# Hybrid decoder layer on eight cores: token pieces loaded two at a time, and weight pairs from chunk 4 instead of chunk 12

### What does this kernel compute?

```python
h = rms_norm(x, norm1_g)
proj = jnp.einsum('bsd,de->bse', h, w_in)          # 2048 -> D_IN
# conv mixer, attention and gated DeltaNet on columns of proj
mix = jnp.concatenate([yc, ya, yg], axis=-1)
x = x + jnp.einsum('bse,ed->bsd', mix, w_out)
h2 = rms_norm(x, norm2_g)
hid = jnp.square(jax.nn.relu(jnp.einsum('bsd,df->bsf', h2, w_up)))
return x + jnp.einsum('bsf,fd->bsd', hid, w_down)  # d_ff = 8192
```

### Which lines change?

Token pieces 2 to 7 come as three transfers of 512 KB (pieces 2 and 3, 4 and 5, 6 and 7), each issued ahead of the even chunk. Pieces 0 and 1 still come singly; piece 1 is now read as the second half of a row of twice the length. Weight chunks are loaded in pairs of 1 MB from chunk 4 on (4 and 5, 6 and 7, 8 and 9, 10 and 11) where they came singly up to chunk 11. The weights lie in HBM in the order of the loads. ScalarE waits for the transfer that holds its piece.

```diff
--- before.py
+++ after.py
@@ -43,7 +43,7 @@
 RING, LATE, HI, WORK = 24, 8, 6, 10
 FIRST_RING = 20
 WARM = 20
-FIRST_PAIR, LAST_PAIRS = 12, 6
+FIRST_PAIR, LAST_PAIRS = 4, 6
 
 
 def loads_of(chunks):
@@ -92,7 +92,7 @@
 
 
 def build(nc, x_first, x_t, x_own, mask, cols, w_kv, weights, out, HA, DA, HG, DG):
-    D = KPC * P * (x_t.shape[0] + 1)
+    D = 2 * KPC * P * x_t.shape[0]
     MT = S // P
     KT = D // P
     CPB = KT // KPC
@@ -102,7 +102,7 @@
     LOAD_OF = {c: u for u, cs in enumerate(LOADS) for c in cs}
 
     AHEAD = 3
-    assert x_t.shape[2] == KPC * S and D == 2048 and MT == 2 and 2 * OWN == P
+    assert x_t.shape[2] == 2 * KPC * S and D == 2048 and MT == 2 and 2 * OWN == P
 
     KV = 2
     assert DG == P and 2 * DA == P and HG == 8 and HA == 8 and HA * DA == NB and OWN == DA
@@ -516,9 +516,10 @@
             for c in range(CHUNKS):
                 if c == 0:
                     sp.dma_start(lead[:, 0:KT + KPC * S], x_first).then_inc(xt_loaded[0], 16)
-                elif c < CPB:
-                    sp.dma_start(buf[c // 2][:, c % 2 * KPC * S:(c % 2 + 1) * KPC * S], x_t[c - 1]).then_inc(
-                        xt_loaded[c], 16)
+                elif c == 1:
+                    sp.dma_start(buf[0][:, KPC * S:2 * KPC * S], x_t[0][:, KPC * S:2 * KPC * S]).then_inc(xt_loaded[1], 16)
+                elif c < CPB and c % 2 == 0:
+                    sp.dma_start(buf[c // 2], x_t[c // 2]).then_inc(xt_loaded[c], 16)
                 if c == CPB + 2:
                     sp.dma_start(cols_sb[:], cols).then_inc(cols_loaded, 16)
                 if c == START[AT_A]:
@@ -678,12 +679,13 @@
 
             def square(j):
                 act.wait_ge(xt_loaded[2 * j], 16)
-                act.wait_ge(xt_loaded[2 * j + 1], 16)
+                if j == 0:
+                    act.wait_ge(xt_loaded[1], 16)
                 act.activation(buf[4 + j], buf[j][:], ACT.Square).then_inc(x_squared, 1)
 
             def piece(c):
                 act.wait_ge(xt_loaded[0], 16)
-                act.wait_ge(xt_loaded[c], 16)
+                act.wait_ge(xt_loaded[c if c == 1 else c - c % 2], 16)
                 for k in range(KPC * c, KPC * (c + 1)):
                     last = act.activation(h_hi(k), x_turned(k), ACT.Copy, scale=gain1[:, k:k + 1])
                 last.then_inc(h_hi_ready, 1)
@@ -1754,9 +1756,9 @@
         seen = (key <= query) & (key > query - P) & (key >= S - have)
         mask = np.where(seen, np.float32(0), np.float32(NEG)).astype(np.float32)
         x_own = x[S - OWN:].reshape(OWN, D // (2 * NB), 2, NB).transpose(2, 0, 1, 3).reshape(P, -1)
-        x_t = x.reshape(S, D // (KPC * P), KPC, P).transpose(1, 3, 2, 0).reshape(-1, P, KPC * S)
-        x_first = np.concatenate([half_first(a["norm1_g"], e, 1).reshape(-1, P).T, x_t[0]], axis=1)
-        maps.append({"x_first": np.ascontiguousarray(x_first), "x_t": np.ascontiguousarray(x_t[1:]), "x_own": np.ascontiguousarray(x_own), "mask": mask,
+        x_t = x.reshape(S, D // (2 * KPC * P), 2 * KPC, P).transpose(1, 3, 2, 0).reshape(-1, P, 2 * KPC * S)
+        x_first = np.concatenate([half_first(a["norm1_g"], e, 1).reshape(-1, P).T, x_t[0][:, 0:KPC * S]], axis=1)
+        maps.append({"x_first": np.ascontiguousarray(x_first), "x_t": np.ascontiguousarray(x_t), "x_own": np.ascontiguousarray(x_own), "mask": mask,
                      **shared[e]})
 
     nc = bacc.Bacc("TRN2", target_bir_lowering=False, num_devices=1, dynamic_dma_scratch_size=1024)
```

### Where does the old version spend its time?

One profiled execution on the slowest core, in us unless ns is written; L12 is line 12 of the kernel. 1 busy time (PEld: TensorE's weight loads), 2 busy tenths in 40 slices (PEclk: granted clock), 3 DMA queues, 4 the chain that ended last, 5 costly groups with the idle time before them and its releaser, 6 DMA issues.

```text
span 529.2 us, 6135 instructions; the slowest of 8 cores (525.5 to 529.2 us)
## 1 busy us (share of the span) xinstructions
PE 457.2 (86%) x2473; PEld 225.0 (43%) x2473; DVE 154.1 (29%) x321; ACT 126.5 (24%) x222; POOL 27.0 (5%) x41
## 2 busy tenths in 40 slices
PE   8999999999999997999999998666766676567667
PEld 7788946787443233655333332221222122122122
DVE  3887744655468995021110000000000000000000
ACT  5874564461414313231010010000000000000000
POOL 2000000000591000000000000000000000000000
PEclk9999999999999997999999999999999999999999
DMA  8999999999999999999999999999999999999994
GB/s 218 336 335 330 337 341 331 340 344 327 336 341 329 345 341 347 338 329 334 344 340 342 339 340 340 339 334 339 339 346 334 342 339 343 329 331 334 341 322 158
DMA packets 27131, 174.56 MB, mean 330 GB/s; under 512 B 3024, under 2 KB 3296, under 8 KB 7648
## 3 DMA queue, kind: packets, MB, share of 16 engines
q1 hardware_dynamic: 26784, 172.60, 96.9%
q10 hardware_dynamic: 320, 1.58, 0.9%
HBM read 173.90 MB, written 0.27 MB: 329 GB/s over the span
## 4 chain that ended last, share of the span: by engine, by line
DMA 55%; PE 31%; DVE 10%; ACT 1%; SPq 1%; issue 1%; POOL 1%; DVEq 0%; ACTq 0%
DMA landing<-in_weights 32%; DMA late_landing<-in_weights 12%; PE main L1319 8%; DMA work_landing<-in_weights 6%; PE main L1312 6%; DMA hi_landing<-in_weights 6%; PE main L1313 6%; PE main L1314 6%; PE side L1539 2%; DVE elim L1200 2%; DVE elim L1196 2%; DVE y L1238 2%; DVE q_all L1147 1%; DVE v_all L1147 1%; POOL du L656 1%
## 5 line engine op out<-in xcount | busy, mean ns | idle before, releaser
L1319 PE MATMUL side<-landing,h_late 128*64 128x512 f32 x264 | 62.9, 600 | 24.2 <-DMA landing<-in_weights 24.2
L1048 DVE TENSOR_TENSOR mix<-q_sq_all 128x256 f32<-128x256 f32 x16 | 6.8, 426 | 246.4 <-ACT q_sq_all L862 246.4
L1312 PE MATMUL main<-w_hi,h_both 128*128 128x512 f32 (+1 forms) x160 | 60.6, 379 | 0.8 <-DVE ring L982 0.6
L1314 PE MATMUL main<-w_hi,h_both 128*128 128x512 f32 (+1 forms) x160 | 59.2, 370 | 0.0
L1319 PE MATMUL main<-landing,mix 128*64 128x512 f32 x212 | 50.9, 601 | 9.1 <-DMA landing<-in_weights 9.0
L869 ACT ACTIVATE tok<-side,rstd 128x512 f32<-128x512 f32 x16 | 11.0, 688 | 183.0 <-PE side L1319 183.0
L1313 PE MATMUL main<-ring,h_both 128*128 128x512 f32 (+1 forms) x144 | 52.9, 367 | 0.0
L1319 PEld LDWEIGHTS side<-landing,h_late 128*64 128x64 f32 x264 | 17.3, 136 | 67.8 <-DMA landing<-in_weights 34.6
L1319 PE MATMUL main<-landing,h_late 128*64 128x512 f32 x184 | 45.6, 616 | 0.0
L963 DVE TENSOR_TENSOR ring<-landing,w_hi 128x1024 fp32r<-128x1024 f32 x25 | 30.2, 1221 | 16.1 <-ACT w_hi L671 16.0
L1312 PEld LDWEIGHTS main<-w_hi,h_both 128*128 128x128 f32 x160 | 30.1, 188 | 8.3 <-issue 3.7
(11 more groups left out here) (281 smaller groups left out, 478.6 us busy)
## 6 DMA issues: line engine op xcount, KB each, us to landing
landing<-in_weights SPq DMA_DIRECT2D x89, 1024.0 KB, 15.5
late_landing<-in_weights SPq DMA_DIRECT2D x24, 1024.0 KB, 15.7
work_landing<-in_weights SPq DMA_DIRECT2D x20, 1024.0 KB, 15.6
hi_landing<-in_weights SPq DMA_DIRECT2D x18, 1024.0 KB, 15.6
landing<-in_weights SPq DMA_DIRECT2D x14, 512.0 KB, 10.0
landing<-in_w_kv SPq DMA_DIRECT2D x4, 544.0 KB, 11.5
landing<-in_weights SPq DMA_DIRECT2D x4, 256.0 KB, 5.4
du<-gate_rows ACTq DMA_DIRECT2D x1, 1024.0 KB, 11.9
```

The source lines that it names most:

```text
L1312: pe.matmul(o, hi, w_h, start=k == 0, stop=False)
L1314: return pe.matmul(o, lo, w_h, start=False, stop=k == KT - 1)
L1319: return pe.matmul(tiles(bank, CT)[rows], left, raw(c)[:, j * CT:(j + 1) * CT], start=first, stop=last)
```

### How fast was the old version?

| | before |
|---|---|
| median of 3 runs | 535.24 us (534.45 to 557.81) |
| profiled execution | 531.29 us |
| its span, slowest core | 529.2 us (cores: 525.5 to 529.2) |
| PE / DVE / ACT / POOL busy | 457.2 / 154.1 / 126.5 / 27.0 us |
| DMA | 174.56 MB, mean 330 GB/s |
| DMA busy, 40 slices | 8, then 9 in each, 4 in the last |
| 1 MB weight loads, issue to landing | 15.5 us (median, `landing`) |
| 512 KB weight loads, issue to landing | 10.0 us |
| PE waits for landings after 230 us | 61.3 us in all |

### What was expected?

The prediction took the input stream to bound the kernel. Its sum was 535.24 - 0.5, about 534.8 us, with nothing added for TensorE's lateness; the range was 533.0 to 536.8 us.

### Did it help?

The edit cost 0.53% of the run time.

| | before | changed |
|---|---|---|
| median | 535.57 us (534.45 to 557.81, 7 runs) | 539.16 us (537.67 to 559.25, 7 runs) |
| ratio to before | | 1.0053, 95% interval 1.003 to 1.0076 |
| profiled execution | 531.29 us | 538.49 us |
| span, slowest core | 529.2 us | 536.2 us (cores: 525.5 to 536.2) |

The account below looks back on a forecast made before the run.

Parts of the forecast that it names:

- What bounds the kernel: Whole kernel: the input stream, 174.56 MB in a 529.2 us span, sets the end; TensorE later only waits for landings.
- The gain of 0.3 us from larger transfers and 0.2 us at the start: First 25 us or so: larger transfers at 339 instead of 333 GB/s save 0.3 us, the start 0.2 us at most.
- The wait at chunk 4: At chunk 4, with 0.79 MB more ahead of it, TensorE stands about 2.3 us, once.
- That TensorE is then 2.3 us late and no more: From chunk 4 until 200 us TensorE runs about 2.3 us late, then makes it good where it waits for data.
- That the queue does not run dry: Weight stream: 12 us of loads in flight against a longest slot wait of 6.0 us; 2.3 us more leaves about 4.
- the strongest way to the other side: Late chunks 4 to 7 stall TensorE repeatedly, slot waits near 120 us outlast the queue: 537.5 us; no separate chance given.

Follow-up runs that it names:

- the second comparison: The changed kernel run again, unchanged, against the kernel before on another chip: ratio 1.0045, interval 1.002 to 1.0071.

### Why was the prediction wrong?

The main cause of the loss: TensorE runs late from chunk 4 on, and it frees the slots of the weight ring too late to keep the weight stream full between about 105 and 135 us. The stream is the bound, so a hole in it reaches the end. With no transfer changed at all and TensorE made about 6 us late by useless matmuls, the kernel took 1.0078 times as long as before (1.0061 to 1.0094), with 288 to 325 GB/s on its cores between 100 and 125 us where 338 to 345 are usual. The lateness of the changed kernel has three parts, and the prediction had the first of them alone: the wait at chunk 4, a granted clock of 0.50 behind it, and stretches at 0.81. On core 4 they came to 2.6, 1.7 and 2.4 us, 6.7 us in all at about 95 us.

*What bounds the kernel* was right. Bytes and the rate of the full stream set the end: on core 6 the changed kernel lacked 3.05 MB between 100 and 150 us, 9.0 us at 338 GB/s, and ended 8.2 us late.

*The gain of 0.3 us from larger transfers and 0.2 us at the start* cannot be seen. With the token pieces alone merged the ratio was 1.0001 (0.9987 to 1.0016), with the weights alone paired 0.9994 (0.9982 to 1.0007).

*The wait at chunk 4*, which now lands together with chunk 5 and behind a larger token transfer, was forecast at 2.3 us and came: 1.5 to 3.0 us on the eight cores, 2.4 to 2.7 on most. (With the 2.4 us of added transfer on top of the 0.2 us that TensorE had waited before, the prediction's own terms give 2.6.) With the tokens alone merged or the weights alone paired the longest wait was 1.2 us.

*That TensorE is then 2.3 us late and no more* was the first step that failed. Against about 67.3 us before, the block `aq` (the first whose weights are multiplied as they land) began at 68.7 and 69.6 us on the two cores that kept their clock, but at 71.1 to 71.6 us on four and at 75.3 and 75.4 us on two. The prediction had no clock in it. The end of the wait at chunk 4 on core 4 of the changed kernel (idle time in brackets), then windows of two microseconds (PE busy first, granted clock third from the end):

```profile
22.45 0.47 PE L1314 MATMUL main<-w_hi,h_both 128*128 128x512 f32 x1 [2.62 <-DVE ring L965]
```

```profile
20.00:22.00 2.00, 0.00 (x0) 0.00 (x0) 0.92 (x1) 2.00 (x4) 0.00 (x0) 1.00 1.07 326
22.00:24.00 2.00, 1.55 (x6) 1.30 (x7) 2.00 (x4) 1.59 (x3) 0.00 (x0) 0.90 1.00 315
24.00:26.00 2.00, 2.00 (x6) 1.52 (x6) 1.43 (x4) 1.49 (x3) 0.00 (x0) 0.50 0.88 308
26.00:28.00 2.00, 2.00 (x8) 1.62 (x7) 2.00 (x4) 2.00 (x3) 0.00 (x0) 0.74 1.01 326
28.00:30.00 2.00, 2.00 (x10) 1.64 (x9) 1.50 (x2) 2.00 (x3) 0.00 (x0) 1.00 1.03 401
```

TensorE stands for 2.6 us, works for about one microsecond at the full clock, and then the granted clock falls to 0.50, 1.2 GHz; it is back at 2.4 GHz by 28 us. Over 20 to 30 us that is 0.83, 1.7 us of work lost behind a wait of 2.6 us. With ten useless matmuls in the place of the wait no core lost clock there, in either of two comparisons. The Trainium skill, "TensorE: Matmul & The Clock Gate", section "The HAM clock gate (the "warmup" mystery)", has TensorE's clock at half rate after idling and at full rate when it is busy; the trace agrees, 0.50 after the wait and 1.00 again later.

The second lowering, to 0.81, came on six of the eight cores. On cores 4 and 5 it fell between 76 and 92 us (0.82 in the mean on core 4), on cores 2 and 3 it ended by 88 us; it took core 4 from 4.3 us late at the start of `aq` to 6.7 us late at the transposes that close it. Cores 6 and 7 had it three times by then, from 15 us on, and a fourth time inside the hole (0.89 between 100 and 125 us). The first 272-column matmul of core 6, before and after:

```profile
54.11 0.28 PE L1312 MATMUL main<-w_hi,h_both 128*128 128x272 f32 x1
60.87 0.28 PE L1314 MATMUL main<-w_hi,h_both 128*128 128x272 f32 x1
```

That is 6.8 us late by 61 us with 2.0 us of waiting, so nearly 5 us came from the clock; core 6 was 8.2 us late at the start of `aq` and 8.4 us at its transposes.

*That the queue does not run dry* was the other step that failed, and it failed at the forecast lateness too. With the wait filled by useless matmuls TensorE kept its clock and was 2.4 us late on most cores, and the kernel took 1.0023 (1.0006 to 1.0039) and on another chip 1.0031 (1.0012 to 1.0049), 1.2 and 1.6 us; its cores moved 327 to 335 and 316 to 334 GB/s between 100 and 125 us. The step was reasoned from the longest single wait for a slot, 6.0 us, against 12 us of loads in flight. That is no measure of the queue: several waits follow one another, and each begins with a shorter queue. SyncE's waits for slots between 95 and 150 us on core 6, before and after (us in total, times, longest us):

```profile
SPq L535 <- PE main L1314: 21.0, 5, 5.7
SPq L536 <- PE main L1316: 35.5, 6, 9.7
```

The time from issue to landing shows the queue's depth directly. The load into `landing` issued between 112 and 118 us, on core 6 before and on core 6 after (count, size, us from issue to landing):

```profile
landing<-in_weights SPq DMA_DIRECT2D x1, 1024.0 KB, 11.6
```

```profile
landing<-in_weights SPq DMA_DIRECT2D x1, 1024.0 KB, 5.8
```

The usual time is 15.5 us. At 11.6 us (9.6 to 11.6 on the eight cores) the queue before was already a part drained; at 5.8 us there was hardly a load ahead, as 1 MB alone takes 3.1 us at 338 GB/s. On core 0 of the changed kernel, 2.4 us late, the load took 8.0 us, and the stream just held with 338 GB/s.

*The size.* With no transfer changed and chunk 4 made ready late by ScalarE, TensorE was about 2 us late at `aq`, and no cost shows: ratio 1.0002, but the interval, 0.9978 to 1.0026, does not exclude the 1.2 us of the changed kernel with its wait filled. The changed kernel took 1.0053 and, again, 1.0045 (1.002 to 1.0071); 6 us late took 1.0078. So the strongest way to the other side that the prediction named, slot waits near 120 us that outlast the queue with 537.5 us, is in the main what happened, and was given too little weight. Its cause was to be more than one stall of TensorE at chunks 4 to 7; there was one stall, and a clock loss behind it. Even that price was 1.7 us short of the measured median, as it had no clock loss in it.

What stays open: how much of the loss is the wait and how much the clock behind it, since 1.0045 and 1.0031 overlap; why a wait of 2.5 us cost core 0 no clock and one of 2.4 us cost core 3 some; and what lowered the clock to 0.81. The trace of the second comparison, on another chip, has no such stretch up to 150 us and a loss that is not to be told from the first, but in all six executions behind the first ratio cores 6 and 7 have a mean clock of 0.943 to 0.955 and one of them ends last. So that lowering very likely has a part in the first loss; how large a part, and whether the change brings the lowering on, is not shown. Whether the larger transfers add anything at equal lateness was not told apart either.

### What carries over to other kernels?

In a kernel bound by its stream, an engine off the critical path may be late only as long as it frees buffers in time; read that margin from the shortest time between issue and landing in the tightest stretch (here 9.6 to 11.6 us before; the stream held where it was 8.0 us and had its hole at 5.8), not from the longest single wait. Pairing two loads delays the first of them by the second, and two such delays of which neither alone shows a cost can together pass the margin. A stop of TensorE of some microseconds has to be priced with the clock behind it: here 2.6 us of waiting became 4.3 us of lateness on one core. And how late an engine is has to be read right ahead of the tight stretch, as more can come on the way: the same core was 6.7 us late there.

### What did the runs show of the hardware?

- Eight cores with the same program did not get the same clock. Of the six cores with no other lowering before 70 us, four, which waited 2.4 to 3.0 us, fell to 0.50 for a short while (0.83 over 20 to 30 us), and two, which waited 1.5 and 2.5 us, did not.
- Six of the cores had windows at 0.81 in the changed kernel's profile, which is neither 2.4 nor 1.2 GHz; on cores 6 and 7 they lie ahead of the wait and behind it. Core 6:

```profile
14.00:16.00 2.00, 2.00 (x9) 1.67 (x10) 1.36 (x4) 1.37 (x2) 0.00 (x0) 0.95 1.01 268
16.00:18.00 2.00, 1.82 (x7) 1.20 (x7) 1.67 (x3) 0.91 (x2) 0.00 (x0) 0.81 1.02 285
18.00:20.00 2.00, 2.00 (x9) 1.65 (x9) 0.26 (x1) 0.05 (x1) 0.00 (x0) 0.81 0.96 307
```

  The same section of the Trainium skill's page "TensorE: Matmul & The Clock Gate" describes a peak-current limit of 13/16, 81.2%, under load on several cores, which takes the whole die. The level agrees with 0.81. The extent does not: cores 4 and 5 of the same die stood at 1.00 between 14 and 20 us while cores 6 and 7 showed 0.86 and 0.87. The measurement decides: here it came to pairs of cores, 6 and 7 together, 4 and 5 together, 2 and 3 together, while cores 0 and 1 kept 1.00 up to 200 us.
- Such a lowering cost little where TensorE waits for the stream anyway: in one trace of the changed kernel with its wait filled, cores 0 and 1 stood at 0.81 from 260 to 410 us and ended at 526.1 and 527.2 us, within the 525.4 to 529.6 us of the others.
- Merging the token pieces lowered the stream between 14 and 20 us from 325 to 347 GB/s to 269 to 298, and went with 334 GB/s and more between 30 and 60 us against 328 to 333; the time stayed the same (ratio 1.0001).
